# A hybrid decoder layer on eight cores: weight loads asked for up to 48 units ahead, halo loads moved in among the last units of the job in front, the last stage's matrices loaded in 16 pieces

**Profiler page.** How to read it: one execution, slowest core, us unless ns; L and a number is a source line. 1 busy time by engine, 2 the same in 40 slices (tenths; PEclk the granted TensorE clock), 3 DMA queues, 4 the chain that set the end, 5 groups by cost and what they waited for, 6 DMA issues and landing times.

```text
span 2193.0 us, 44429 instructions; the slowest of 8 cores (2179.7 to 2193.0 us)
## 1 busy us (share of the span) xinstructions
PE 1757.0 (80%) x14352; PEld 1082.0 (49%) x14352; DVE 1297.8 (59%) x2014; ACT 1184.3 (54%) x2190; POOL 495.5 (23%) x579
## 2 busy tenths in 40 slices
PE   3676776895798986988769886774877999999997
PEld 1454454563565654665446664442443445444443
DVE  3454355564456562655526665785885677777763
ACT  3544465684576872877638785884987111111110
POOL 1032202313204141131411322331223011111101
PEclk8798878898899997999979998998998999999999
DMA  7498755499776996979957698799586488887766
GB/s 181 131 214 231 130 157 146 133 186 175 169 177 160 196 194 147 193 171 182 160 162 201 169 179 193 161 170 169 161 171 149 140 212 219 230 222 194 198 169 169
DMA packets 133135, 387.67 MB, mean 177 GB/s; under 512 B 15392, under 2 KB 87600, under 8 KB 128656
## 3 DMA queue, kind: packets, MB, share of 16 engines
q10 hardware_dynamic: 5680, 178.06, 36.9%
q1 hardware_dynamic: 97024, 119.95, 20.2%
q0 software_dynamic: 30208, 86.82, 19.0%
HBM read 360.08 MB, written 230.06 MB: 269 GB/s over the span
## 4 chain that ended last, share of the span: by engine, by line
PE 53%; ACT 12%; issue 11%; DMA 9%; DVE 9%; another core or an unknown queue 3%; ACTq 1%; POOL 1%; SPq 1%; DVEq 0%; POOLq 0%
PE ps L1165 17%; PE ps L1277 9%; PE ps L1162 7%; PE ps L1296 4%; PE ps L1309 4%; DMA rw<-win 4%; PE ps L1224 4%; PE ps L1204 3%; ACT expt L1431 2%; DMA xT<-scr_x 2%; PE ps L1176 2%; DVE pt L1610 2%; ACT nl L1412 2%; ACT nl L1416 2%
## 5 line engine op out<-in xcount | busy, mean ns | idle before, releaser
L1165 PE MATMUL ps<-xT,rw 128*128 128x512 bf16 x2368 | 626.0, 399 | 77.6 <-DMA xT<-scr_x 49.7
L1610 DVE TENSOR_TENSOR pt<-expt,mask 128x512 bf16<-128x512 f32 x512 | 392.4, 783 | 246.8 <-ACT expt L1431 234.7
L1165 PEld LDWEIGHTS ps<-xT,rw 128*128 128x128 bf16 x2368 | 232.4, 103 | 319.7 <-issue 127.1
L1431 ACT ACTIVATE expt<-ps 128x512 f32<-128x512 f32 x512 | 297.0, 603 | 55.0 <-PE ps L1204 45.2
L1383 ACT ACTIVATE sq<-ps 128x512 bf16<-128x512 f32 x257 | 151.6, 590 | 226.1 <-PE ps L1165 225.1
L1412 ACT ACTIVATE nl<-ps,epsS 128x512 f32<-128x512 f32 x257 | 176.3, 686 | 169.2 <-PE ps L1176 166.0
L1162 PE MATMUL ps<-rw,xT 128*128 128x128 bf16 x3328 | 224.6, 226 | 28.6 <-DMA rw<-win 14.3
L1162 PEld LDWEIGHTS ps<-rw,xT 128*128 128x128 bf16 x3328 | 212.1, 121 | 38.7 <-issue 32.2
L1224 PE MATMUL ps<-pt,rd 128*128 128x128 bf16 (+1 forms) x1280 | 179.8, 269 | 48.6 <-DVE tt L1623 28.6
L1826 POOL COPY ra<-sq 64x512 bf16<-64x512 bf16 x64 | 65.4, 1022 | 623.6 <-DVE sq L1570 498.4
L1204 PE MATMUL ps<-ra,rd 128*128 128x128 bf16 (+1 forms) x1280 | 152.3, 235 | 22.1 <-ACT expt L1431 9.7
(11 more groups left out here) (174 smaller groups left out, 2568.0 us busy)
## 6 DMA issues: line engine op xcount, KB each, us to landing
xT<-scr_x SPq DMA_DIRECT2D x40, 1024.0 KB, 16.5
sa<-ca ACTq DMA_DIRECT2D x32, 1020.0 KB, 11.1
ra<-ca POOLq DMA_DIRECT2D x48, 512.0 KB, 8.8
rw<-win POOLq DMA_DIRECT2D x72, 256.0 KB, 19.7
rb<-x SPq DMA_DIRECT2D x32, 512.0 KB, 6.9
rb<-xh SPq DMA_DIRECT2D x16, 512.0 KB, 8.5
scr_x<-xT POOLq DMA_DIRECT2D x8, 1024.0 KB, 9.3
scr_ab<-ra SPq DMA_DIRECT2D x64, 128.0 KB, 6.9
```

The costliest lines, as they stand in the source:

```text
L1165: ins = pe.matmul(bank[:, 0:u.ncols], lhsT=wt[:, n, :], rhs=rhs, start=(n == 0), stop=(n == 7))
L1431: act.activation(out=EXPT[u.t % 3][:, :], in_=PS[3 + u.st][:, :], func=AF.Exp, scale=0.125).then_inc(s_exp, 1)
L1610: dve.tensor_tensor(out=PT[u.t % 4][:, :].rearrange("p (a c) -> p a c", c=256), in0=EXPT[u.t % 3][:, :].rearrange("p (a c) -> p a c", c=25 ...
```

**Timings so far.**

- median of 3 runs: 2184.35 us (2183.07 to 2189.69)
- profiled execution: time / span: 2194.63 us / 2193.0 us
- PE, DVE, ACT, POOL busy: 80%, 59%, 54%, 23%
- DMA: moved, mean rate: 387.67 MB, 177 GB/s
- 520 to 540 us (end of the first A job): PE busy 5.67 us, granted clock 0.78, DMA share 0.99
- 820 to 840 us (end of the second): PE busy 5.72 us, granted clock 0.62, DMA share 0.94
- 1500 to 1520 us (job B): PE busy 7.54 us, granted clock 0.86, DMA share 1.01
- 1520 to 1540 us (job B): PE busy 6.80 us, granted clock 0.54, DMA share 0.71
- 1560 to 1580 us (job B): PE busy 15.81 us, DVE 17.96, ACT 18.33, clock 1.00
- 1740 to 2193 us (gates, merges, output): PE busy 433.07 us of 453, clock 0.99

**Computes.**

```python
h = rms_norm(x, gain)
parts = split(h @ w_in)                       # q, k, v of 3 dilated groups x 8 heads, q, k, v of B, z_A, z_B, g_A, g_B
# mixer A: groups (window, dilation) = (128,1), (512,4), (2048,16); q and k RMS-normed per head, ALiBi;
#          the three groups combined by their softmax denominators
# mixer B: sliding window of 128, 8 query heads on 2 kv heads, a sink logit per head
a = o_A * silu(z_A);  b = o_B * silu(z_B)
mixed = sigmoid(g_A) * (a @ w_branch_a) + sigmoid(g_B) * (b @ w_branch_b)
y = x + mixed @ w_out
# the same for one new token of each of 128 samples, against caches; the caches are returned shifted by one row
```

**Modification.** Three edits. The halo loads of job c + 1 stand in the order inside job c: the two large ones (K3, V3) ahead of the xT load that ends window 6, the four small ones in window 7, after its sixth unit; those of job B likewise. A weight chunk that is first used after the halo stage is asked for 48 units ahead of its first use instead of 16, if its slot is free by then. The two branch matrices (1 MB each in SBUF) and the output matrix (2 MB) load as 4, 4 and 8 pieces of 256 KB, one for every second unit of job B, where they were three loads.

```diff
+    def halo_far(c, sl3):
+        return [load_halo(K3S[sl3], K3S[sl3].ap, (scr_kh[2][c], keptk[2][c])),
+                load_halo(V3S[sl3], V3S[sl3].ap, (scr_vh[2][c], keptv[2][c]))]
+
+    def halo_near(c, z):
+        return [load_halo(K2S[z], K2S[z].ap, (scr_kh[1][c], keptk[1][c])),
+                load_halo(V2S[z], V2S[z].ap, (scr_vh[1][c], keptv[1][c])),
+                load_halo(K1S[z], K1S[z].ap[:, 384:512], (scr_kh[0][c], keptk[0][c])),
+                load_halo(V1S[z], V1S[z].ap[:, 3:4, :], (scr_vh[0][c], keptv[0][c]))]
...
+    M += halo_far(0, 0) + halo_near(0, 0)
     for c in range(4):
...
-        M.append(load_halo(K3S[s3], K3S[s3].ap, (scr_kh[2][c], keptk[2][c])))
-        M.append(load_halo(V3S[s3], V3S[s3].ap, (scr_vh[2][c], keptv[2][c])))
-        M.append(load_halo(K2S[z], K2S[z].ap, (scr_kh[1][c], keptk[1][c])))
...
+                if gw == NW - 1:
+                    place(us[n_first:n_first + 1])
+                    M += halo_near(c + 1, ring[0] % 4) if c < 3 else halo_b(ring[0] % 4)
+                    n_first += 1
                 place(us[n_first:])
                 if c == 0 and s < NSB - 1:
                     xfill[w] = xfill_now
+                if gw == NW - 2 and c < 3:
+                    M += halo_far(c + 1, (s3 + 1) % 2)
...
-    fin_loads += [(WPA, wba_d.rearrange("p (k c) -> p k c", c=1024), d_wpa, "rb"), (WPB, wbb_d.rearrange("p (k c) -> p k c", c=1024), d_wpb, "rb")]
-    fin_loads += [(WOUT, wout_d.rearrange("p (k c) -> p k c", c=1024), d_wout, "o3")]
+    for part, src_d, dsem in ((WPA, wba_d, d_wpa), (WPB, wbb_d, d_wpb)):
+        fin_loads += [(part[:, k, :], src_d[:, 1024 * k:1024 * k + 1024], dsem, "rb") for k in range(4)]
+    fin_loads += [(WOUT[:, k, :], wout_d[:, 1024 * k:1024 * k + 1024], d_wout, "o3") for k in range(8)]
...
-        wloads.setdefault(min(max(fi + 2, first[ck] - 16), first[ck]), []).append((ck, slot, before))
+        ahead = 16 if first[ck] < n_halo else 48
+        wloads.setdefault(min(max(fi + 2, first[ck] - ahead), first[ck]), []).append((ck, slot, before))
...
-                    q.wait_ge((d_wpa, d_wpb)[half], 16)
+                    q.wait_ge((d_wpa, d_wpb)[half], 64)
...
-                    q.wait_ge(d_wout, 16)
+                    q.wait_ge(d_wout, 128)
```

More of the change, by code:

```diff
@@ L609, in next_sz, with halo_b @@
         return (rSZ[0] - 1) % 3
+    def halo_far(c, sl3):
[6 more added lines that the diff above has]
+                load_halo(V1S[z], V1S[z].ap[:, 3:4, :], (scr_vh[0][c], keptv[0][c]))]
+    def halo_b(z):
+        us = []
+        for kv, (ks, vs) in enumerate(((K1S, V1S), (K2S, V2S))):
+            us.append(load_halo(ks[z], ks[z].ap[:, 384:512], (scr_kb[kv], keptkb[kv])))
+            us.append(load_halo(vs[z], vs[z].ap[:, 3, :], (scr_vb[kv], keptvb[kv])))
+        return us
+    M += halo_far(0, 0) + halo_near(0, 0)
     for c in range(4):
@@ L616, in build_program @@
         sl = lambda n, base=base: (base + n) % 4
-        z = sl(0)
-        M.append(load_halo(K3S[s3], K3S[s3].ap, (scr_kh[2][c], keptk[2][c])))
-        M.append(load_halo(V3S[s3], V3S[s3].ap, (scr_vh[2][c], keptv[2][c])))
-        M.append(load_halo(K2S[z], K2S[z].ap, (scr_kh[1][c], keptk[1][c])))
-        M.append(load_halo(V2S[z], V2S[z].ap, (scr_vh[1][c], keptv[1][c])))
-        M.append(load_halo(K1S[z], K1S[z].ap[:, 384:512], (scr_kh[0][c], keptk[0][c])))
-        M.append(load_halo(V1S[z], V1S[z].ap[:, 3:4, :], (scr_vh[0][c], keptv[0][c])))
         for s in range(NSB):
@@ L731, in build_program @@
     sl = lambda n: (base + n) % 4
[L732 to L736, removed]
     first_b = len(M)
```

**After the run.** The kernel now needs 1.0% less time.

| | before | after |
|---|---|---|
| median | 2187.02 us (4 runs, 2183.07 to 2290.61) | 2163.61 us (4 runs, 2161.61 to 2164.91) |
| ratio of after to before | | 0.9898, 95% interval 0.9876 to 0.9921 |
| profiled execution: time / span | 2194.63 / 2193.0 us | 2161.61 / 2160.0 us |
| median of the eight cores' spans | 2188.7 us | 2152.0 us |

The kernel is 1.0% faster, 22 us by the ratio, where 41 us were forecast. (A few executions with one die some per cent slower, that of 2290.61 us among them, are left out of all ratios.) The kernel before was timed again beside every group of experiments, and its median ran from 2182 to 2205 us; the ratio, not the time, is what can be compared from here on. The profiled execution of the kernel before took 2194.63 us, 10 us more than its median of 2184.35 us, so a difference of two profiles, 33 us here, says too much.

The account below looks back on a forecast made before the run. Transfer waits in job B (otherwise bound by ScalarE and VectorE) and at job boundaries were taken as lost time. Job B's 25 us plus the boundaries' 16 us (24 - 10 + 2) made 41 us: 2184 to about 2143 us, range 2115 to 2170.

Parts of the forecast that it names:

- 22 us back in job B, and 3 more for the clock: Job B: spreading the 4 MB ends TensorE's 24.3 us stall, 22 us back; clock no longer falls to 0.54, 3 us.
- A third of the 71 us of waits, and 2 us for the clock: Job boundaries: five of ten chunks leave the heap, saving 24 us of xT and weight waits, plus 2 us for the clock.
- Less 10 us for xT behind the halo loads: Job boundaries: halo loads now stand ahead of the last xT loads in the same queue, costing 10 us.
- The last stage stays as it is: Last stage: PE is busy 433 of 453 us, so no change was expected.

Follow-up runs that it names:

- the pieces in a heap: The kernel before with the last stage's matrices in 16 pieces of 256 KB, all issued at the same three units as the whole loads; ratio 0.9987.

**Why the prediction was right in its direction and its gain nearly twice the measured one.**

Forecast were 2143 us, 41 us less than before, in a range of 2115 to 2170 us; measured were 2163.61 us, or 22 us less by the ratio.

**The main cause of the gain is the early weight loads**, those asked for up to 48 units ahead of their first use instead of 16. With them alone the kernel takes 0.9913 of its time before (0.9889 to 0.9937), 19 us; the whole change gives 0.9898, 22 us. TensorE's waits for weights fell from 21.9 to 6.0 us in the median of the cores and those for xT from 51.8 to 46.0, as five of ten chunks left the stretch in which all 16 DMA engines are busy. (The fall for weights is clear on every core. That for xT is smaller than the spread of the cores, 33.0 to 58.5 us, but the kernel with early weights and pieces shows it again, 45.6 us, and the two with pieces and late weights do not, 51.5 and 50.2.) The queues' part from 740 to 840 us, around the end of the second A job, shows the chunks leave: packets, MB and share of the engines' time on core 1, first before the change, then with the early weights alone.

```profile
q10 hardware_dynamic: 339, 10.15, 50.5%
q1 hardware_dynamic: 6228, 6.10, 25.1%
q0 software_dynamic: 1440, 2.62, 20.8%
```

```profile
q10 hardware_dynamic: 340, 10.21, 48.1%
q1 hardware_dynamic: 7150, 7.17, 26.9%
q0 software_dynamic: 720, 1.31, 11.4%
```

q0 is GpSimd's queue, and its bytes halve, 10 chunks of 256 KB to 5; q10, the cache copies, has half of the engines' time in both kernels and was not in my sum at all.

**"22 us back in job B, and 3 more for the clock": this is the step that failed most, in its size.** I had said that a 128 KB store does not land while the output matrix (2 MB, one load of 46.4 us) is under way, that GpSimd, ScalarE and TensorE then stand waiting in a chain, and that pieces end this. They do: TensorE's longest wait for ScalarE fell from 25.4 to 6.5 us. But the chain has one more link, which I had overlooked. Ahead of the small store, in the same queue of SyncE, stands a load of xT. These are its line and the store's in the kernel before, issued at 1463.50 and 1470.29 us (KB, us to landing):

```profile
xT<-scr_x SPq DMA_DIRECT2D x1, 1024.0 KB, 66.3
...
scr_ab<-ra SPq DMA_DIRECT2D x1, 128.0 KB, 59.8
```

Both land at 1530 us, 2 us behind the output matrix, and GpSimd goes on at 1530.29 us. In job B the slowest xT load took 64 to 66 us in the median of the cores in all four kernels with whole matrices, 55 us with the pieces in a heap and 43 to 47 us in the five with spread pieces. The small stores become faster as that load does; what they would gain if they stood ahead of it, no run shows.

Job B became shorter by 16 us, not 25 (288.2 to 272.4 us in the median of the cores; 272.3 with the pieces alone). The small stores are still waited for: GpSimd's wait for them fell from 32.5 us in one part to 21.1 us in three on core 1, not to nothing. The clock recovered only in part: 0.86 and 0.54 from 1500 to 1520 and 1520 to 1540 us before the change, 1.00 and 0.74 after it; what this gave is not separated from the 16 us. And of these 16 us the call, whose time is that of its slowest core, got 4 us with the pieces alone (interval: 10 us faster to 3 us slower) and 11 us beside the other two edits (0.9949 without the pieces, 0.9898 with them). Part of the loss comes ahead of the slowest core: with the pieces alone the median core gained 10 us over the whole call (2170.5 to 2160.2 us, in 16 and 9 executions), not 16. Where the other 6 us go isn't settled; part may be the profile of before, which took longer than most executions of its kernel. That the slowest core lies further above the median core (14.4 us, and 10.7 before) is within the noise.

**"A third of the 71 us of waits, and 2 us for the clock": right in kind.** The 71 us are TensorE's waits for xT and for weights at the boundaries between jobs. That is 26 us for the early weights, and they gave 19. Of the weight waits three quarters went, not a third; of the xT waits a ninth.

**"Less 10 us for xT behind the halo loads": right in direction, too small, and for a reason that was half right.** The halo edit, which asks for the next job's halo keys and values inside the job in front, alone makes the kernel 0.83% slower (0.53 to 1.13%), 18 us; taking it out of the full change gives 0.9827 in place of 0.9898, 15 us. I had put it down to the order in SyncE's queue. With the two large halo loads moved behind the xT load of window 6 the ratio stayed at 0.9894. TensorE's waits for xT rose by the halo edit in all three pairs of kernels with and without it: from 51.8 to 59.9 us alone, 46.0 to 58.9 beside the early weights, 45.6 to 57.5 beside both others. My reading, which no run separates further, is that what counts is the 1.6 MB more asked for ahead of the boundary, where the engines are full (share 1.03 and 1.04 from 1020 to 1060 us). In the kernel after, at the end of the third A job, the xT load behind the large halo loads was issued in 4 us and took 55 us to land. With the large ones behind it, it was the last xT load that came late, because SyncE was held up for 49 us in issuing six small stores ahead of it. I had also counted four boundaries with the large loads ahead; the edit moves them at three, and at the last one, to job B, only small ones. The windows of the kernel after, 20 us each (busy us of PE, PEld, DVE, ACT, POOL, granted clock, DMA share, GB/s):

```profile
1020.00:1040.00 20.00, 16.49 (x135) 10.55 (x136) 12.30 (x18) 14.04 (x27) 7.48 (x9) 1.00 1.03 233
1040.00:1060.00 20.00, 6.91 (x49) 3.88 (x47) 8.17 (x10) 8.66 (x17) 6.89 (x5) 0.81 1.04 192
1060.00:1080.00 20.00, 6.23 (x20) 2.66 (x21) 0.92 (x2) 2.29 (x4) 0.00 (x0) 0.51 0.91 193
```

The wait of 26 us runs through the second and ends in the third, at 1073.77 us: TensorE was busy 7 and 6 of 20 us, the clock fell to 0.81 and then near its lower level (0.51 of 2.4 GHz, so 1.2 GHz), and the other engines were nearly empty in the third. The halo loads gave nothing in return that can be seen: before the change TensorE waited for a halo load for 0.3 us in the median of the cores.

The Trainium skill, DMA: Bandwidth & Descriptors, section "Issuing engines are not separate DMA queues", says that what SyncE, ScalarE and GpSimd start ends on the same 16 engines and interleaves there. By that rule, fewer bytes from GpSimd help SyncE's loads, and the trace agrees: with the early weights alone GpSimd's share fell from 20.8 to 11.4% around the boundary, and the waits for SyncE's xT loads from 51.8 to 46.0 us.

**The sum.** Forecast 25 + 26 - 10 = 41 us. Measured, in the order of the experiments: weights 19 us, then the halo edit takes 8 of it back (early weights and halo edit together 0.9949, 11 us), then the pieces bring 11 (0.9898, 22 us). The three alone would give 0.9979 if they multiplied (0.9983 x 0.9913 x 1.0083), so the whole change is 0.8% better than that, give or take 0.5%. Whether the edits really help each other is open: for the median core the two pairs that can be compared multiply out (early weights and pieces 0.9835, the product of the two alone 0.9843; early weights and halo edit 0.9971, the product 0.9954).

**"The last stage stays as it is"**: 524.7 to 520.8 us from the first gate to the end, with 520 to 522 us in every other kernel, those with the untouched matrices too; so the 4 us are not the pieces' doing; the execution in which the kernel before was profiled was long.

**What to carry to other kernels.**

When transfers are late at a boundary, first ask which transfer isn't waited for: moving that one earlier, into a stretch where the DMA engines are already full, delayed the ones that are, at 0.83% of the call. Moving loads that are waited for out of the full stretch paid 0.87%. When a small store lands late, look at what stands ahead of it in its own queue, and not only at the largest load under way. Count a stall that every core's trace shows as worth less to the call than its length, until a run with that one edit says otherwise: here 24 us in the trace were 4 to 11 us of the call.

**What the runs showed of the hardware that was not expected.**

- A queue that only issues can itself be the wait: in the kernel after SyncE took 31.33 us to issue one 64 KB store at 1031.70 us and 0.69 us for another of 64 KB in front of it, while the DMA share was 1.03 to 1.04. With the large halo loads behind the xT load of window 6 it took 49 us to issue six small stores, and TensorE waited 21.09 us for the xT load behind them, which landed within 8 us of its issue. The kernel before had such issues too (25.10 us for one halo load).
- A small store can take as long as the large load ahead of it in its queue: in job B of the kernel before, a 128 KB store issued 7 us behind a 1 MB load took 59.8 us to land and the load 66.3 us; the median of such stores is 6.9 us.
- Cutting a load helps even when nothing is spread: the same 4 MB, issued at the same three units in pieces of 256 KB, cut the stall behind it from 25.4 to 14.9 us and job B by 11 us. The Trainium skill, DMA: Bandwidth & Descriptors, section "Rules for kernel authors", asks for 1 MiB or more per DMA for the highest bandwidth. No run here measures the bandwidth of one load; what counted here was how soon a 128 KB store lands beside the load, and the pieces cost no time that the runs show (ratio 0.9987 in a heap, 0.9983 spread).
